# Key norms, and the norm ahead of key/value, from one sum per token

### What does this kernel compute?

```python
def rms_norm(x, g):
    xf = x.astype(jnp.float32)
    y = xf * lax.rsqrt(jnp.mean(xf * xf, axis=-1, keepdims=True) + EPS)
    return (y * g.astype(jnp.float32)).astype(x.dtype)

def shared_kv(x, c, ada_w, ada_b, norm_g, w_kv, k_norm_g):
    bsz, s, _ = x.shape
    shift, scale = ada_mod(c, ada_w, ada_b, 2)
    h = rms_norm(x, norm_g) * (1 + scale) + shift
    k, v = jnp.split(h @ w_kv, 2, axis=-1)
    k = rms_norm(k.reshape(bsz, s, N_KV_HEADS, HEAD_DIM), k_norm_g)
    v = v.reshape(bsz, s, N_KV_HEADS, HEAD_DIM)
    ...
```

### Which lines change?

The norm ahead of key/value: four products with 32 columns of ones (`quarter_sums`) put the sums of the 512 tokens on 128 partitions; VectorE transposes them, mean, root and reciprocal are taken on a 128x4 column block, VectorE multiplies the identity with the four columns to a 128x512 diagonal, and a product of ones with it spreads the reciprocal roots over all rows of a PSUM bank, which VectorE reads directly; ScalarE copies it to `rstd` for later use.

The key norms: both heads of a step are taken together in the same manner (128x8 columns, a 128x1024 diagonal, two products that spread it). In the programs of the engines, the sums of step m-1 stay between the two products of step m; the diagonal of step m-1 stands on VectorE behind the two input tiles of step m, and the spreading products on TensorE behind the second product of step m; the final multiply of step m-1 comes in step m+1. `k_raw` has two pairs of buffers.

```diff
@@ -254,10 +254,10 @@
 
         kT = at("kT", U, KVH * T)
         v1 = at("v1", U + 12 * KB, TT * KVH * P)
-        k_raw = [at(f"k_raw{j}", BH + 16 * KB + j * TILE, T) for j in range(2)]
-        k_sq = [at(f"k_sq{j}", BH + 20 * KB + j * TILE, T) for j in range(2)]
-        k_ms = [at(f"k_ms{j}", BH + 24 * KB + j * TILE, T) for j in range(2)]
-        k_rt = [at(f"k_rt{j}", BH + 28 * KB + j * TILE, T) for j in range(2)]
+        k_raw = [[at(f"k_raw{m}{j}", BH + (16 + 8 * m) * KB + j * TILE, T) for j in range(2)] for m in range(2)]
+        k_squares = at("k_squares", BH + 20 * KB, 2 * T)
+        k_diag = at("k_diag", BH + 28 * KB, 2 * T)
+        token_sums = at("token_sums", TMP + 2 * TILE, 2 * TT * QUAD)
         v_raw = [at(f"v_raw{j}", BL + 16 * KB + j * TILE, T) for j in range(2)]
 
         y_high = at("y_high", BH, KD * T, F32R)
@@ -364,6 +364,7 @@
         vs_ready, ws_ready, mix_ready, mix_taken = sem("vs_ready"), sem("ws_ready"), sem("mix_ready"), sem("mix_taken")
         y32_ready, y_high_ready, y_ready = sem("y32_ready"), sem("y_high_ready"), sem("y_ready")
         k_stat, k_ms_ready, k_root, k_done = sem("k_stat"), sem("k_ms_ready"), sem("k_root"), sem("k_done")
+        k_diag_ready, k_spread, rstd_kept = sem("k_diag_ready"), sem("k_spread"), sem("rstd_kept")
         v1_turned, v1_stored = sem("v1_turned"), sem("v1_stored")
         dist_ready, bias_ready = sem("dist_ready"), sem("bias_ready")
         p_cleared = sem("p_cleared")
@@ -398,6 +399,7 @@
         MX, NM, LS, LI = 16, 18, 20, 22
         F_P, F_S, F_RT, F_R, X_S, X_RT, X_R, EPS_1, EPS_4 = 0, 8, 12, 24, 28, 32, 36, 92, 93
         Q_MS, Q_RT, Q_R = 24, 36, 48
+        K_MS, K_RT, K_R = 24, 32, 40
         SHIFT_A, GATE_A, SHIFT_KV, SHIFT_B, GATE_B = 0, 16, 24, 40, 56
 
         def col(name, n=0):
@@ -837,21 +839,22 @@
                 for s in range(2):
                     chunk(2 * i + (q0 + s))
                     product(s, i + t0, s, tall, 0, b_high, b_low, 0, AN)
-            sums(1)
+            pe.wait_ge(sq_added, KD)
+            quarter_sums(pe, sc[0][:, 0:TT * QUAD], acc_sq[:, :]).then_inc(stat_ready, 1)
             pe.wait_ge(ada_used, 6 * KD)
             ada_sum(ada3_acc, 7)
+            pe.wait_ge(diag_ready, 2)
+            pe.matmul(misc[:, :], ones[:, :], diag[:, :], start=True, stop=True).then_inc(spread_ready, 1)
 
 
             def kv_after(m):
                 if m < 3:
                     pe.wait_ge(evac[1], T0["kv"] // 2 + m + 1)
                     if m > 0:
-                        pe.wait_ge(k_ms_ready, 2 * m)
+                        pe.wait_ge(k_ms_ready, m)
                     else:
                         pe.wait_ge(ms_ready, 2)
-                    for j in range(2):
-                        pe.matmul((misc, tr[0])[j][:, :], ones[:, :], k_sq[j][:, :], start=True, stop=True)\
-                            .then_inc(k_stat, 1)
+                    quarter_sums(pe, sc[0][:, 0:2 * TT * QUAD], k_squares[:, :]).then_inc(k_stat, 1)
                 else:
                     for j in range(2):
                         n = 2 * (m - 3) + j
@@ -864,6 +867,18 @@
                             mm = pe.transpose(sc[1 + j][:, t * P:(t + 1) * P], v_t, ident[:, :])
                         mm.then_inc(v1_turned, 1)
 
+            def k_spreads(m):
+
+                pe.wait_ge(k_diag_ready, m + 1)
+                if m > 0:
+                    pe.wait_ge(k_done, 2 * m)
+                else:
+                    pe.wait_ge(rstd_kept, 1)
+                    pe.wait_ge(h32_ready, 2 * KD)
+                for j in range(2):
+                    pe.matmul((misc, tr[0])[j][:, :], ones[:, :], k_diag[:, j * T:(j + 1) * T], start=True, stop=True)\
+                        .then_inc(k_spread, 1)
+
             for m in range(6):
                 chunk(C0["kv"] + m)
                 product(0, T0["kv"] // 2 + m, m % 2, wide, 0, b_high, b_low, 0, KD,
@@ -871,6 +886,8 @@
                 if m > 0:
                     kv_after(m - 1)
                 product(1, T0["kv"] // 2 + m, m % 2, wide, 1, b_high, b_low, 0, KD)
+                if 1 <= m <= 3:
+                    k_spreads(m - 1)
             kv_after(5)
 
 
@@ -1430,26 +1447,31 @@
                     next_high(i + q0, s, 2 * i + (t0 + s))
                     act.wait_ge(evac[s], i + (t0 // 2 + 1))
                     square(seg(xT, (2 * i + s) * T, T), s, 1, 2 * i + s)
-            root(1)
+            act.wait_ge(ms_ready, 2)
+            act.activation(tiny[:, V_RT:V_RT + 4], tiny[:, V_MS:V_MS + 4], ACT.Sqrt).then_inc(root_ready, 1)
             act.wait_ge(tile_ready, TILES_END["ao"])
             for k in range(KD):
                 high_of(n1[k % 2][:, :], b_high, k, h32_ready, KD + k + 1, h_high_ready,
                         shift=ada[:, SHIFT_KV + k:SHIFT_KV + k + 1])
+            act.wait_ge(spread_ready, 2)
+            act.wait_ge(h32_ready, 2 * KD)
+            act.activation(rstd[:, :], misc[:, :], ACT.Copy).then_inc(rstd_kept, 1)
 
 
             for m in range(6):
                 next_high(C0["kv"] // 2 + m // 2, m % 2, T0["kv"] + 2 * m)
                 if 1 <= m <= 3:
-                    for j in range(2):
-                        act.wait_ge(k_ms_ready, 2 * (m - 1) + j + 1)
-                        act.activation(k_rt[j][:, :], k_ms[j][:, :], ACT.Sqrt).then_inc(k_root, 1)
+                    act.wait_ge(k_ms_ready, m)
+                    act.activation(tiny[:, K_RT:K_RT + 8], tiny[:, K_MS:K_MS + 8], ACT.Sqrt).then_inc(k_root, 1)
                 for t in range(2):
                     act.wait_ge(tile_ready, T0["kv"] + 2 * m + t + 1)
                     if m < 3:
                         if m > 0:
-                            act.wait_ge(k_done, 2 * (m - 1) + t + 1)
-                        act.activation(k_raw[t][:, :], acc[t][:, :], ACT.Copy)
-                        act.activation(k_sq[t][:, :], acc[t][:, :], ACT.Square).then_inc(evac[t], 1)
+                            act.wait_ge(k_stat, m)
+                        if m == 2:
+                            act.wait_ge(k_done, t + 1)
+                        act.activation(k_raw[m % 2][t][:, :], acc[t][:, :], ACT.Copy)
+                        act.activation(k_squares[:, t * T:(t + 1) * T], acc[t][:, :], ACT.Square).then_inc(evac[t], 1)
                     else:
                         n = 2 * (m - 3) + t
                         if n >= 2:
@@ -2091,33 +2113,56 @@
                                              in1=ada3_acc[:, :], op0=ALU.mult, op1=ALU.add).then_inc(ada_used, 1)
                     residual(2 * i + (t0 + s + 1), s, 2 * i + s, GATE_A)
                     add_square(1, 2 * i + s, s)
-            reciprocal_root(1)
+            dve.wait_ge(stat_ready, 1)
+            own.done(dve.transpose(token_sums[:, 0:TT * QUAD], sc[0][:, 0:TT * QUAD]))
+            dve.tensor_scalar(tiny[:, V_MS:V_MS + 4], first_of(token_sums[:, 0:TT * QUAD]), 1.0 / D, EPS, ALU.mult, ALU.add)\
+               .then_inc(ms_ready, 1)
+            dve.wait_ge(root_ready, 2)
+            own.done(dve.reciprocal(tiny[:, V_R:V_R + 4], tiny[:, V_RT:V_RT + 4]))
+            dve.tensor_tensor(diag[:, :].rearrange("p (t q) -> p t q", t=TT),
+                              ident[:, None, :].broadcast_to([P, TT, P]),
+                              tiny[:, V_R:V_R + 4].rearrange("p (t q) -> p t q", q=1).broadcast_to([P, TT, P]),
+                              ALU.mult).then_inc(diag_ready, 1)
             dve.wait_ge(tile_ready, TILES_END["ao"])
-            apply(KD, lambda k: derived_col(A_KV + k), lambda k: ada_col(SHIFT_KV + k), b_high, b_low)
+            dve.wait_ge(spread_ready, 2)
+            apply(KD, lambda k: derived_col(A_KV + k), lambda k: ada_col(SHIFT_KV + k), b_high, b_low, spread=misc)
             ada_columns(7, 8, 0)
 
             def kv_after(m):
                 if m < 3:
-                    for j in range(2):
-                        dve.wait_ge(k_stat, 2 * m + j + 1)
-                        dve.tensor_scalar(k_ms[j][:, :], (misc, tr[0])[j][:, :], 1.0 / P, EPS, ALU.mult, ALU.add)\
-                           .then_inc(k_ms_ready, 1)
-                    for j in range(2):
-                        dve.wait_ge(k_root, 2 * m + j + 1)
-                        own.done(dve.reciprocal(k_rt[j][:, :], k_rt[j][:, :]))
-                        n = 2 * m + j
-                        k_n = (kT[:, n * T:(n + 1) * T], k_raw[j][:, :], k_rt[j][:, :])
-                        if n >= NKV:
-                            k_n = (k_n[0].rearrange("p (t i) -> p i t", t=4), k_n[1].rearrange("p (i t) -> p i t", t=4),
-                                   k_n[2].rearrange("p (i t) -> p i t", t=4))
-                        dve.scalar_tensor_tensor(out=k_n[0], in0=k_n[1], scalar=derived_col(SC_K), in1=k_n[2],
-                                                 op0=ALU.mult, op1=ALU.mult).then_inc(k_done, 1)
+                    dve.wait_ge(k_stat, m + 1)
```

(32 more changed lines are left out.)

### What does the profiler show before the change?

The page is one execution under the profiler, slowest core; times in us unless marked ns, Lnnn a source line. Parts: engine busy times, 40 slices in busy tenths (PEclk is TensorE's granted clock), DMA queues, the critical chain, the costliest instruction groups (busy, mean ns, idle before and its releaser), DMA issues.

```text
span 1919.0 us, 22232 instructions
## 1 busy us (share of the span) xinstructions
PE 1829.7 (95%) x8618; PEld 1493.1 (78%) x8618; DVE 1047.5 (55%) x1498; ACT 736.6 (38%) x1008; POOL 52.7 (3%) x103
## 2 busy tenths in 40 slices
PE   4999999989999999999999999999999999999998
PEld 3788888856877777778888887987667888888887
DVE  6336666458566667654444314699876453333223
ACT  4445554224355555432322214323453342223212
POOL 1000001000000000100000000000000000000000
PEclk8999999989999999999999999999999999999999
DMA  8346565521322212233333232232223323342321
GB/s 331 134 131 190 175 176 173 152 77 66 88 66 66 66 50 62 66 94 104 88 111 97 101 108 88 78 120 66 66 66 105 93 76 100 88 120 77 121 88 66
DMA packets 246679, 201.10 MB, mean 105 GB/s; under 512 B 6386, under 2 KB 225860, under 8 KB 245572
## 3 DMA queue, kind: packets, MB, share of 16 engines
q1 hardware_dynamic: 238048, 166.25, 29.3%
q0 software_dynamic: 8064, 33.56, 5.0%
q10 hardware_dynamic: 484, 0.16, 0.0%
HBM read 197.83 MB, written 2.11 MB: 104 GB/s over the span
## 4 chain that ended last, share of the span: by engine, by line
PE 77%; DVE 13%; ACT 5%; issue 3%; DMA 1%; DVEq 0%; SPq 0%; POOL 0%; ACTq 0%; POOLq 0%
PE acc L700 13%; PE acc L701 13%; PE acc L702 13%; PE sc L1066 6%; DVE s_s_row L2166 4%; PE acc L1066 3%; DVE s_w_low L1830 2%; PE tr L1066 2%; ACT s_w_high L1326 2%; PE ob L1066 2%; PE misc L1066 2%; PE sc L701 1%; PE sc L702 1%; DMA s_ada_w<-in_a_ada_w 1%; PE sc L700 1%
## 5 line engine op out<-in xcount | busy, mean ns | idle before, releaser
L1830 DVE TENSOR_TENSOR s_w_low<-s_raw,s_w_high 128x2048 fp32r<-128x2048 f32 (+1 forms) x149 | 337.1, 2263 | 356.2 <-ACT s_w_high L1326 356.1
L1326 ACT ACTIVATE s_w_high<-s_raw 128x2048 fp32r<-128x2048 f32 x151 | 284.6, 1885 | 205.0 <-PE acc L1066 167.7
L700 PE MATMUL acc<-s_h_high,s_w_high 128*128 128x512 f32 x880 | 345.1, 392 | 1.6 <-DVE s_sg L2402 1.6
L701 PE MATMUL acc<-s_h_low,s_w_high 128*128 128x512 f32 x880 | 342.5, 389 | 0.0
L702 PE MATMUL acc<-s_h_high,s_w_low 128*128 128x512 f32 x880 | 342.5, 389 | 0.0
L700 PEld LDWEIGHTS acc<-s_h_high,s_w_high 128*128 128x128 f32 x880 | 165.3, 188 | 37.6 <-issue 4.0
L702 PEld LDWEIGHTS acc<-s_h_high,s_w_low 128*128 128x128 f32 x880 | 165.2, 188 | 34.2
L701 PEld LDWEIGHTS acc<-s_h_low,s_w_high 128*128 128x128 f32 x880 | 165.3, 188 | 33.7 <-issue 0.2
L1702 ACT ACTIVATE s_hid_high<-s_hd 128x512 fp32r<-128x512 f32 x44 | 27.8, 632 | 219.3 <-DVE s_hd L2411 119.0
L891 PE MATMUL acc<-s_h_high,s_w_high 128*128 128x512 f32 x256 | 107.6, 420 | 2.2 <-DVE s_w_low L1830 1.4
L700 PE MATMUL acc<-s_b_high,s_w_high 128*128 128x512 f32 x224 | 91.5, 409 | 11.7 <-DVE s_b_low L1879 7.7
(11 more groups left out here) (460 smaller groups left out, 3354.4 us busy)
## 6 DMA issues: line engine op xcount, KB each, us to landing
s_raw<-in_a_w_in SPq DMA_DIRECT2D x48, 512.0 KB, 5.0
s_raw<-in_ffn_w_gate SPq DMA_DIRECT2D x44, 512.0 KB, 4.0
s_raw<-in_ffn_w_up SPq DMA_DIRECT2D x44, 512.0 KB, 5.2
s_raw<-in_ffn_w_down SPq DMA_DIRECT2D x40, 512.0 KB, 4.1
s_raw<-in_w_in SPq DMA_DIRECT2D x36, 512.0 KB, 4.4
s_raw<-in_b_w_in SPq DMA_DIRECT2D x32, 512.0 KB, 4.8
s_ada_w<-in_b_ada_w POOLq DMA_DIRECT2D x24, 512.0 KB, 5.0
s_ada_w<-in_a_ada_w POOLq DMA_DIRECT2D x8, 1024.0 KB, 12.4
```

Of the source, the lines that this page charges most:

```text
L700: pe.matmul(bank[b][:, :], w_high[:, o:o + P], hi, start=(k == 0), stop=False, skip_group_check=grouped)
L701: pe.matmul(bank[b][:, :], w_high[:, o:o + P], lo, start=False, stop=False, skip_group_check=grouped)
L1326: act.activation(w_high[:, part], raw[:, part], ACT.Copy).then_inc(w_high_ready, 1)
L1830: dve.tensor_tensor(w_low[:, w], raw[:, w], w_high[:, w].bitcast(F32), ALU.subtract).then_inc(w_ready, 1)
```

### What were the times without the change?

| what | value |
|---|---|
| median time | 1919.51 us |
| profiled execution, time and span | 1920.68 us, span 1919.0 us |
| PE busy | 1829.7 us (95%) |
| DVE busy | 1047.5 us (55%) |
| ACT busy | 736.6 us (38%) |
| chain that ended last, by engine | PE 77%, DVE 13%, ACT 5%, issue 3% |
| PE busy in 412 to 425 us of the span | 4.38 of 13 us, granted clock 0.61 |
| PE and DVE busy in 455 to 470 us | 11.57 and 13.37 of 15 us, granted clock 0.98 |
| PE and DVE busy in 470 to 485 us | 15.00 and 13.23 of 15 us, granted clock 0.91 |

### What was expected?

The prediction took TensorE to bound this stage, losing time where it waits. Its terms, -2.3 - 6 + 1.5 + 14.4 + 5.4 = +13 us, shaded by one, gave 1931.5 us, range 1924.5 to 1937.0.

### What happened to the run time?

New time over old: 1.0073, so slower.

The changed kernel takes 1934.07 us (median of 4 runs, 1933.25 to 1934.54), the kernel before 1919.81 us beside it: ratio 1.0073, 95% interval 1.006 to 1.0086. It is slower by about 14 us. The span of the profiled execution went from 1919.0 to 1932.6 us.

The account below looks back on a forecast made before the run.

Parts of the forecast that it names:

- norm ahead of key/value shorter: Before the first key/value products: full-tile reciprocal, mean and root leave the chain, for about 2.3 us gained.
- old waits for ScalarE's evictions, and the slow stretch behind one: Key steps: some 17 us leave VectorE, removing two TensorE waits and their slow stretch, about 6 us gained.
- sums per token, three times: Key steps: the quarter sums cost TensorE about 0.5 us a step, 1.5 us in all.
- three stops for the diagonal: Steps 1 to 3: TensorE idles some 4.8 us behind the second product until the diagonal is written, 14.4 us in all.
- low clock behind the stops: After each stop in steps 1 to 3 TensorE pays the low clock, about 1.8 us each, 5.4 us in all.
- The last step: Whole sum: +13 us shaded by one, since steps with less VectorE work may close up later.
- The rival: Key steps: diagonal written before the second product ends, TensorE never stops, about 1913 us; chance of faster 0.06.

### Why was the prediction right, and which of its terms was too small?

The prediction was that the kernel gets slower, to 1931.5 us with a range of 1924.5 to 1937.0, because TensorE would stop three times for a diagonal that VectorE writes too late. It took 1934.07 us, against 1919.81 before (ratio 1.0073, 1.006 to 1.0086).

**The main cause is VectorE's order.** In three steps of the key/value stage TensorE's program has the products that spread the key norms directly behind the step's second product. The diagonal that they read stands in VectorE's program behind two input tiles for the next projection, and these need a high part from ScalarE, which first evicts that same second product. So the diagonal can never be written before the product it should hide behind has ended. The trace shows 13.3 us of TensorE waiting for it, in three waits of at most 4.6 us. With the diagonal put ahead of the two tiles on VectorE, and nothing else changed, the waits are gone and the kernel takes 1913.84 us, 20 us less than the change and 6 us less than the kernel before (ratio 0.9966).

**Term by term**, forecast against what the traces show:

| term | forecast, us | measured, us |
|---|---|---|
| norm ahead of key/value shorter | -2.3 | -2.1 |
| old waits for ScalarE's evictions, and the slow stretch behind one | -6 | -4.0 and -1.6 |
| sums per token, three times | +1.5 | +2.3 |
| three stops for the diagonal | +14.4 | +13.3 |
| low clock behind the stops | +5.4 | +7.7 |

- The norm: with this part of the change alone the kernel took 1917.76 us, about 2 us less than before. Right.
- The old waits: two, of 3.43 and 0.61 us, are gone. Behind the longer one three row blocks (of three products each) took 3.72 us; behind a stop of the same length without a slow stretch, in the run with only the norm changed, they took 2.14.
- The sums: the step from the last row block ahead of them to the second behind them is 2.14 us (441.88 to 444.02), against 2 x 0.68 between row blocks: 0.8 us each, not 0.5, because the price was taken from the products' busy time, without what the next product loses behind them.
- The stops: TensorE idled 4.60, 4.60 and 4.12 us ahead of the first spread. The forecast of 4.8 us was read from step 0 of the kernel before, where the same chain existed and TensorE didn't wait for it: 3.15 us from the end of the second product to the end of the low parts, plus 1.7 us for the columns and the diagonal (0.2 and 1.2 us measured). The chain is right, its last piece 0.3 us too long.
- The low clock is the term that was too small. It was sized by the three slow row blocks that followed a 3.43 us stop before, at about 1.8 us (1.6 by the 3.72 and 2.14 us above). Here the two spreading products also ran slowly (their pair began 1.87 us apart instead of 0.86), and each slow stretch cost 2.6 us: with small filler products that keep TensorE busy during the stop, the spreads and two row blocks took 3.21 us instead of 5.83, and the kernel 1928.3 us.
- The last step, to shade the sum of +13 by one because steps with less VectorE work might close up, had no row behind it and went the wrong way. The terms as measured add up to +15.6 us; the traces show +15.5 at the start of the next projection and +13.6 at the end. Most of that last difference is a low clock (0.79 and 0.86 of full speed) that the profiled execution before had around 760 us, in untouched code, and the one after did not.

The rival, that the diagonal would be written in time and about 1913 us remain, was ruled out by the program order, and the rows bear that out. Its time was right for the order that avoids the stop: 1913.84 us.

The granted clock around the stops, 0.77 to 0.91 over stretches of 15 us, is a mix of the two levels of 2.4 and 1.2 GHz; the products show them as 0.39 and 0.63 us. The Trainium skill ("TensorE: Matmul & The Clock Gate", section "HAM oscillation — how this bites in real kernels") describes a kernel that stops before each tile and starts each one at the low clock. By that, the trace agrees: each of the three stops was followed by slow products.

### What carries over to other kernels?

When a chain is moved off a busy engine, follow each link to what stands ahead of it in the program of its engine: a cheap step (0.2 and 1.2 us here) behind a slow wait is worth the whole wait, and here the input tiles, which could wait (put behind the diagonal, they kept TensorE waiting nowhere), stood ahead of the diagonal that TensorE needed next. Some 18 us less VectorE work on the key norms (30.2 us busy before, 12.0 after) brought a loss of 14 us in one order and a gain of 6 us in the other. A stop of TensorE should be priced with the slow stretch that can follow it, counted from the products that really follow.

### What did the runs show of the hardware that was not expected?

- Stops of almost the same length, 3.43 and 3.45 us, were followed by three slow row blocks (0.62 to 0.63 us a product) in the kernel before, and by none (0.47, then 0.39 us) with only the norm changed. The Trainium skill ("TensorE: Matmul & The Clock Gate", section "What's actually happening") says that the window in which the monitor behind the clock looks at the engine runs freely and isn't reset when the kernel starts; these two rows fit that, but no run here shows the monitor itself. So one profiled execution can differ from another of the same code by slow stretches alone: around 760 us, in code that is the same in all, the kernel before had one (granted clock 0.79 and 0.86), the changed kernel and the one with only the norm changed had none (1.00).
- Twenty small fp32 products (128x128) were enough to hold the clock through the stop: granted clock 1.00 from 455 to 470 us, against 0.87 without them, and no slow row block behind any of the three stops.
- A reciprocal of a 128x512 tile takes VectorE 3.34 us, about five times a multiplication of that size (0.69 us for the diagonal of the norm); on 128x8 columns it takes 0.195 us.
